# Input weights scaled by two engines, and a new order of the stages, in a gated-delta encoder layer

### What is the reference?

```python
h = rmsnorm(x, ln_pre)                                  # x (rows, 1024)
proj = h @ w_in                                         # 1024 x 4104
b_a, c_a, x_a, z_a, qkv, z_g, a_dec, b_beta = split(proj)
y_a = b_a * causal_conv3(c_a * x_a) * silu(z_a)         # 512 channels
q, k, v = split(silu(causal_conv4(qkv)))                # 4 heads of 128 each; q, k l2-normalised
g, beta = -exp(a_log) * softplus(a_dec + dt_bias), sigmoid(b_beta)
# per token: S = exp(g) (I - beta k k^T) S + beta k v^T ;  o = q^T S / sqrt(128)
y_g = rmsnorm_head(o) * silu(z_g)
y = x + rmsnorm(concat(y_a, y_g) @ w_out, ln_post)      # also: conv caches and final S
```

### What does the change do?

The second half of each of the 32 w_in pieces is scaled by ScalarE (`wca` counts it), the first half still by VectorE; what needed `wcv` now needs both. `edge` shifts each kind of projection by itself in the first and last blocks, and the inverse, its levels and the recurrence by themselves in the first and last tiles. All tables have new slots and ranks; of them only those of the loads and the projections are shown. The tables TOKENS, INVERSE, INVERSE1, LEVEL, LEVEL1, RECUR and RECUR1 are changed in the same way.

```diff
 LOAD = {
-        "wc": [-97.15, -91.6, -81.65, -67.45, -32.25, -23.35, -16.6, -16.5, -13.7, -11.75, -2.75, 0.75, 1.1, 1.45, 2.9, 5.1, 6.3, 11.8, 12.4, 12.95, 13.15, 13.75, 14, 16.75, 18.05, 21.2, 24.85, 25.4, 26.75, 28.75, 29.85, 30.4, 35.45, 36.05, 39.35, 49.65, 57.55, 58.35, 59.05, 63]}
-FIRST = {"s0": (44.5, 6), "sbs": (65.25, 3), "s3x": (81.5, 5), "osx": (83.75, 0), "so": (84.75, 0)}
-
-HEAD = {"block": [-0.25, 0, 0], "token": [-8.25, -8.25, 0], "tile": [0, 0, 0, 0, 0]}
-TAIL = {"block": [0, -0.25], "token": [0, 0], "tile": [0, -0.25, -0.25, -0.25, 0]}
-
-PAIRS = {"q": [0, 3, 4.25, 10, 17.75, 21], "g": [6.5, 8.5], "z": [5.75, 13.25], "c": [23.5, 27.75],
-         "x": [26.25, 32.25], "b": [31.25, 47]}
+        "wc": [-109.65, -92.6, -62.65, -36.15, -33.7, -28.2, -25.7, -17.6, -17, -13.85, -12.75, -12.45, -9.4, -0.55, -0.05, 0.7, 2.75, 3.45, 3.9, 4.05, 6.6, 8.55, 10.75, 12.1, 17.4, 20.55, 22.15, 25.9, 28.8, 29.5, 30.3, 30.6, 37.05, 38.6, 41.7, 51.05, 51.15, 51.6, 53.75, 58.3]}
+FIRST = {"s0": (65.25, 5), "sbs": (69.25, 2), "s3x": (80.5, 6), "osx": (83.75, 7), "so": (73, 0)}
+
+HEAD = {"token": [-7.75, -7.25, 0.5], "q": [-1.25, 0.5, 0], "g": [1.25, -0.75, -0.75], "z": [-4.5, 2.5, -0.75],
+        "c": [-0.5, 0.25, 1], "x": [-1.75, 0.25, 0.25], "b": [1, 1, 0], "inv": [0, 0.5, 0, 0, -0.25],
+        "lev": [0.25, 0, 0.5, 0, 0], "rec": [0, 0, 0, 0, 0]}
+TAIL = {"token": [0, 0], "q": [0, 0], "g": [0, -1.5], "z": [-0.5, 2], "c": [0.5, 1.25], "x": [-0.25, 0],
+        "b": [1.75, 13], "inv": [0, -0.25, -0.25, -0.25, 0], "lev": [0.5, 0, -0.25, 0, -0.25],
+        "rec": [0, -0.25, -0.75, 0, 5.5]}
+
+PAIRS = {"q": [0.25, 3, 4, 9.75, 18, 20.5], "g": [7.25, 8.25], "z": [6.25, 13.25], "c": [22.75, 28],
+         "x": [26.5, 32.25], "b": [31, 47.25]}
 
...
-AFTER = {"mm1": (0, 9), "ev": (2, 3), "hin": (-3.75, 6), "hout": (1.5, 3), "tap": (3, 6), "conv0": (4.25, 2),
+AFTER = {"mm1": (0, 9), "ev": (2, 6), "hin": (-2.5, 7), "hout": (1.25, 8), "tap": (3, 3), "conv0": (4.5, 8),
...
-        x0 = 2 * SLOTS * b + edge("block", b, nb)
-
-        def after(slot, what, stage, x):
-            add(x0 + slot + AFTER[what][0], AFTER[what][1], stage, b, x)
+        x0 = {kind: 2 * SLOTS * b + edge(kind, b, nb) for kind in PAIRS}
+
+        def after(kind, slot, what, stage, x):
+            add(x0[kind] + slot + AFTER[what][0], AFTER[what][1], stage, b, x)
 
         for kind, slots in PAIRS.items():
             for i, s in enumerate(slots):
-                add(x0 + s, 7, "mm", b, (kind, i, 0))
-                after(s, "mm1", "mm", (kind, i, 1))
-                after(s, "ev", kind + "ev", i)
+                add(x0[kind] + s, 7, "mm", b, (kind, i, 0))
+                after(kind, s, "mm1", "mm", (kind, i, 1))
+                after(kind, s, "ev", kind + "ev", i)
         for i, s in enumerate(PAIRS["q"]):
-            after(s, "hin", "hin", i)
-            after(s, "tap", "tap", i)
-            after(s, "hout", "hout", i)
-            after(s, "conv0", "conv", (i, 0))
-            after(s, "conv1", "conv", (i, 1))
-            after(s, "silu", "silu", i)
...
     for t in range(2 * nb - 1):
-        a = SLOTS * t + START + edge("tile", t, 2 * nb - 1)
+        a, lev, rec = (SLOTS * t + START + edge(kind, t, 2 * nb - 1) for kind in ("inv", "lev", "rec"))
         for stage, (slot, rank) in (INVERSE1 if t % 2 else INVERSE).items():
             add(a + slot, rank, stage, t)
         for v in range(1, NLEV + 1):
             for stage, slots in (LEVEL1 if t % 2 else LEVEL).items():
-                add(a + slots[v - 1], 2, stage, t, v)
+                add(lev + slots[v - 1], 2, stage, t, v)
         for stage, (slot, rank) in (RECUR1 if t % 2 else RECUR).items():
             late = 7 if t == 0 and stage in ("yadd", "yst") else 0
             if stage[:-1] in ("out", "ysq"):
-                add(a + slot, rank, stage[:-1], t, int(stage[-1]))
+                add(rec + slot, rank, stage[:-1], t, int(stage[-1]))
             else:
-                add(a + slot + late, rank, stage, t)
+                add(rec + slot + late, rank, stage, t)
     return [e[3:] for e in sorted(out)]
...
-        def wdone(i):
-
-            return 2 * i if i <= 32 else 32 + i
-
-        WALL = wdone(40)
+        WALL = 40
 
         class Once:
...
-                    w.wait_ge(s["wcv"], wdone(i - NSTG + 1))
+                    w.wait_ge(s["wcv"], i - NSTG + 1)
+                    w.wait_ge(s["wca"], min(i - NSTG + 1, 32))
                     e.dma_start(out=wstage(i), in_=src).then_inc(s["d_w%d" % (i % NSTG)], 16)
...
                     c = CHUNK[kind][k] + hf
-                    w.wait_ge(s["wcv"], 8 * WBLK.index(c // 4) + 8)
+                    w.wait_ge(s["wcv"], 4 * WBLK.index(c // 4) + 4)
+                    w.wait_ge(s["wca"], 4 * WBLK.index(c // 4) + 4)
...
-                if st == "xsq":
+                if st == "wc" and i < 32:
+                    _, dst, k = wpiece(i)
+                    w.wait_ge(s["d_w%d" % (i % NSTG)], 16 * (i // NSTG + 1))
+                    e.activation(out=dst[:, 1, :], in_=half(wstage(i), 1, 512), func=AF.Copy,
+                                 scale=lnpre_t[:, k + 1:k + 2]).then_inc(s["wca"], 1)
+                elif st == "xsq":
                     w.wait_ge(s["d_x"], 16 * (b + 1))
...
                     if k is None:
                         e.tensor_copy(out=dst, in_=wstage(i)).then_inc(s["wcv"], 1)
                     else:
-                        for j in range(2):
-                            e.tensor_scalar(out=dst[:, j, :], in0=half(wstage(i), j, 512), scalar1=lnpre_t[:, k + j:k + j + 1],
-                                            scalar2=None, op0=ALU.mult).then_inc(s["wcv"], 1)
+                        e.tensor_scalar(out=dst[:, 0, :], in0=half(wstage(i), 0, 512), scalar1=lnpre_t[:, k:k + 1],
+                                        scalar2=None, op0=ALU.mult).then_inc(s["wcv"], 1)
```

More of the change, by code:

```diff
@@ L66 @@
 NSTG = 5
[L68 to L71, removed]
+TOKENS = {"xsq": (-5, 0.5, 1), "hb": (11.25, 3.75, 7), "xt": (15.25, 3.25, 2), "hT": (14, 7.5, 7),
+          "cm": (35.75, 5.75, 3), "dexp": (42.75, 2.25, 0), "ctw": (27.5, 0.5, 1), "cbl": (29.75, 2.5, 1),
+          "xrs": (9, 17.25, 0), "ab": (25, 22.5, 7), "abe": (26, 25, 6), "gexp": (29, 7, 0), "gg": (29.25, 4.75, 7),
+          "tiny": (30.75, 2.5, 3), "egx": (31.75, 4, 0)}
@@ L72 @@
 SINGLE = ("xrs", "ab", "abe", "gexp", "gg", "tiny", "egx", "ctw", "cbl")
-AFTER = {"mm1": (0, 9), "ev": (2, 3), "hin": (-3.75, 6), "hout": (1.5, 3), "tap": (3, 6), "conv0": (4.25, 2),
-         "conv1": (5, 2), "silu": (8.25, 6), "xtap": (0.5, 5), "xconv": (3.75, 0), "mixa": (4.5, 2), "uh": (46, 4),
-         "tq": (48.25, 7)}
+AFTER = {"mm1": (0, 9), "ev": (2, 6), "hin": (-2.5, 7), "hout": (1.25, 8), "tap": (3, 3), "conv0": (4.5, 8),
+         "conv1": (5, 0), "silu": (8.25, 7), "xtap": (1.5, 8), "xconv": (4.25, 1), "mixa": (4.75, 8), "uh": (42, 1),
+         "tq": (31.25, 4)}
@@ L78 @@
 START = 47
[L79 to L101, removed]
+INVERSE = {"qsq": (-7.1, 5), "kv": (-1.5, 0), "ksq": (0.7, 1), "nrm": (1.3, 3), "gtn": (1.65, 5), "kk": (-6.5, 1),
+           "gts": (3.65, 1), "kd": (4.15, 3), "vs": (4.65, 6), "q0": (4.75, 8), "kq": (7.85, 8), "t0": (6.35, 6),
+           "q0t": (7, 1), "p0": (7.35, 5), "attn": (8.25, 6), "fa": (6.85, 7), "mg": (23.95, 7), "mge": (24.35, 4),
+           "mx": (27.45, 7), "mxe": (27.6, 0)}
@@ new lines @@
+INVERSE1 = {"qsq": (-1.55, 5), "kv": (-2.4, 2), "ksq": (2.9, 1), "nrm": (4, 3), "gtn": (5, 5), "kk": (3, 1),
+            "gts": (5.35, 1), "kd": (11.05, 7), "vs": (6.15, 6), "q0": (7.2, 3), "kq": (11.9, 1), "t0": (11, 6),
+            "q0t": (10, 6), "p0": (10.35, 2), "attn": (13.6, 8), "fa": (12.15, 7), "mg": (23.35, 4),
+            "mge": (23.25, 7), "mx": (25.7, 7), "mxe": (24.95, 7)}
+LEVEL = {"lv": (8.5, 10.75, 15.5, 18.25, 20.25, 22.75), "lve": (8.75, 13.25, 17.5, 20.5, 22, 23.5)}
+LEVEL1 = {"lv": (10.75, 12.5, 13.5, 14.5, 16.75, 20.5), "lve": (11.75, 14.25, 16, 16.25, 19.75, 21.75)}
@@ new lines @@
+RECUR = {"s1k": (24.7, 7), "r": (26.1, 1), "s1q": (31.65, 8), "ov": (33.25, 8), "s2": (30.75, 1), "z": (32, 5),
+         "s3": (32.85, 1), "os": (35.25, 1), "sbf": (32.95, 0), "osq": (37.25, 6), "osr": (37.75, 1),
+         "ff": (38.1, 2), "fin": (41.05, 0), "mix": (41.95, 5), "out0": (44.65, 1), "out1": (45.6, 1),
+         "ysq0": (43.55, 5), "ysq1": (46.05, 4), "yss": (44.45, 2), "yrs": (46.7, 3), "yn": (47.35, 7),
+         "yadd": (48.35, 3), "yst": (46.8, 3)}
+RECUR1 = {"s1k": (27, 1), "r": (29.1, 4), "s1q": (32.45, 8), "ov": (34.4, 8), "s2": (32.35, 6), "z": (34.05, 5),
+          "s3": (35.8, 5), "os": (38, 1), "sbf": (37.2, 5), "osq": (39.2, 6), "osr": (40.05, 0), "ff": (39.65, 1),
+          "fin": (42.2, 0), "mix": (42.85, 5), "out0": (44.55, 3), "out1": (46.3, 8), "ysq0": (43.5, 8),
+          "ysq1": (45.75, 6), "yss": (46.8, 6), "yrs": (44.1, 0), "yn": (50.85, 7), "yadd": (56, 3),
+          "yst": (41.95, 3)}
```

(36 more changed lines are left out.)

### What does the profiler show before the change?

The page is one execution under the profiler, slowest core; times in us unless marked ns, Lnnn a source line. Parts: engine busy times, 40 slices in busy tenths (PEclk is TensorE's granted clock), DMA queues, the critical chain, the costliest instruction groups (busy, mean ns, idle before and its releaser), DMA issues.

```text
span 1802.3 us, 67118 instructions; the slowest of 8 cores (1791.6 to 1802.3 us)
## 1 busy us (share of the span) xinstructions
PE 1684.6 (93%) x22268; PEld 1323.5 (73%) x22268; DVE 1602.9 (89%) x3891; ACT 1290.1 (72%) x3012; POOL 950.6 (53%) x1485
## 2 busy tenths in 40 slices
PE   1689999999999999999999999999999999999983
PEld 1567777777787777777877787778777777787761
DVE  3689999999999999999999999999999899999972
ACT  2557777777777777777777777777777777787641
POOL 1144566555555665555556555555566565555551
PEclk9789999999999999999999999999999999999986
DMA  8832223332332233323222333232223322322122
GB/s 266 254 113 72 49 72 84 84 73 72 84 73 56 66 84 84 72 72 84 72 61 67 84 84 73 72 84 72 58 64 84 84 72 72 84 73 60 38 59 67
DMA packets 46091, 148.73 MB, mean 83 GB/s; under 512 B 5428, under 2 KB 11192, under 8 KB 45752
## 3 DMA queue, kind: packets, MB, share of 16 engines
q1 hardware_dynamic: 36392, 110.35, 19.5%
q0 software_dynamic: 9360, 34.08, 11.5%
HBM read 108.50 MB, written 35.92 MB: 80 GB/s over the span
## 4 chain that ended last, share of the span: by engine, by line
PE 61%; ACT 12%; issue 10%; DVE 9%; DMA 4%; POOL 1%; ACTq 1%; SPq 0%; DVEq 0%; POOLq 0%
PE ps_pP L587 33%; PE ps_pT L779 6%; PE ps_pO L779 4%; ACT sb_GTi L830 4%; PE ps_pL L668 3%; ACT sb_pq L890 2%; PE ps_pT L683 2%; DVE sb_accq L991 2%; PE ps_pP L578 2%; DVE sb_hb L953 2%; ACT sb_accq L849 2%; ACT L872 2%; PE ps_pL L673 1%; PE ps_pS L731 1%; DVE sb_vs L1053 1%
## 5 line engine op out<-in xcount | busy, mean ns | idle before, releaser
L587 PE MATMUL ps_pP<-sb_hT,sb_w_in_bf 128*128 128x256 bf16 (+1 forms) x8448 | 999.8, 274 | 27.4 <-ACT sb_pre L839 12.7
L587 PEld LDWEIGHTS ps_pP<-sb_hT,sb_w_in_bf 128*128 128x128 bf16 x8448 | 798.9, 99 | 127.2 <-issue 33.7
L991 DVE SCALAR_TENSOR_TENSOR sb_accq<-sb_pre,sb_prm,sb_accq 128x256 f32<-128x256 f32 (+1 forms) x1188 | 527.6, 507 | 34.5 <-ACT sb_accq L849 32.4
L890 ACT CAST sb_pq<-ps_pL 128x512 bf16<-128x512 f32 (+1 forms) x325 | 179.2, 551 | 44.3 <-PE ps_pL L673 43.5
L839 ACT COPY sb_pre<-ps_pP 128x512 f32<-128x512 f32 (+1 forms) x198 | 117.6, 594 | 102.3 <-PE ps_pP L587 101.6
L849 ACT ACTIVATE sb_accq<-sb_pre,sb_prm 128x256 f32<-128x256 f32 (+1 forms) x396 | 182.3, 521 | 6.2 <-ACT sb_pre L839 0.4
L1290 POOL TENSOR_TENSOR sb_rstd<-sb_va,sb_pw 128x1 f32<-128x1 f32 x65 | 35.8, 550 | 233.8 <-DVE sb_va L1128 233.8
L1282 POOL TENSOR_TENSOR sb_ff<-sb_fb,sb_pw 128x4 f32<-128x4 f32 x65 | 71.7, 1103 | 156.1 <-DVE sb_fb L1116 156.1
L1242 POOL TENSOR_TENSOR sb_qsq<-sb_qkvT 128x512 bf16<-128x512 bf16 x65 | 67.7, 1042 | 136.9 <-ACT sb_qkvT L856 136.9
L856 ACT ACTIVATE sb_qkvT<-sb_accq 128x512 bf16<-128x512 f32 (+1 forms) x198 | 126.1, 637 | 7.3 <-DVE sb_accq L991 4.5
L796 ACT ACTIVATE sb_hb<-sb_xt 128x1024 bf16<-128x1024 f32 x65 | 68.7, 1057 | 63.1 <-DMA sb_xt<-xp 57.6
(11 more groups left out here) (190 smaller groups left out, 3558.3 us busy)
## 6 DMA issues: line engine op xcount, KB each, us to landing
sb_xt<-xp SPq DMA_DIRECT2D x32, 1024.0 KB, 7.7
sb_xres<-xp POOLq DMA_DIRECT2D x64, 512.0 KB, 6.1
yp<-sb_xres SPq DMA_DIRECT2D x64, 512.0 KB, 3.0
sb_cb<-rows SPq DMA_DIRECT2D x32, 512.0 KB, 4.2
sb_xres<-w_in SPq DMA_DIRECT2D x14, 512.0 KB, 8.3
sb_yt<-w_in SPq DMA_DIRECT2D x6, 512.0 KB, 8.1
sb_stA<-w_in SPq DMA_DIRECT2D x6, 512.0 KB, 8.3
sb_stB<-w_in SPq DMA_DIRECT2D x6, 512.0 KB, 7.1
```

The costliest lines, as they stand in the source:

```text
L587: ins = e.matmul(bank(kind, b, k)[:, hf * nt(b):(hf + 1) * nt(b)], lhsT=w_in_bf[:, kk, c * 128:(c + 1) * 128], rhs=hT[b % 2][:, kk, 0:nt(b ...
L890: e.copy(out=pq[x % 2][:, 0:n].rearrange("p k h i -> p (k h i)"), in_=pL[:, 0:256 * n]).then_inc(s["lqe"], 1)
L991: e.scalar_tensor_tensor(out=av[:, c], in0=pv[:, c, :, j:j + ln], scalar=cqw_t[:, c0 + c, j:j + 1], in1=av[:, c], op0=ALU.mult, op1=ALU.ad ...
```

### How long did it take before?

| | |
|---|---|
| timed runs | 1803.35, 1924.11 and 1968.78 us (median 1924.11) |
| profiled execution | 1803.88 us, span of its slowest core 1802.3 us |
| spans of the 8 cores | 1791.6 to 1802.3 us, mean granted TensorE clock 0.972 to 0.980 |
| TensorE busy | 1684.6 us (93%), 22268 products |
| VectorE busy | 1602.9 us (89%) |
| ScalarE busy | 1290.1 us (72%) |
| GpSimd busy | 950.6 us (53%) |
| DMA | 148.73 MB, 83 GB/s over the span |

### What was expected?

TensorE was taken to bound the kernel through the middle, leaving gain only at the edges: 1803.35 - 4 (head) - 1 (tail) = 1798 us, range 1785 to 1812.

### Did it help?

Change in run time: +0.21%.

| | before | changed |
|---|---|---|
| median of 18 timed runs | 1801.94 us | 1806.79 us |
| lowest | 1799.21 us | 1803.18 us |
| ratio | 1 | 1.0021, 95% interval [1.0014, 1.0029] |
| spans of the 8 cores, profiled execution | 1791.6 to 1802.3 us | 1792.4 to 1805.1 us |
| TensorE, VectorE, ScalarE busy, slowest core | 1684.6, 1602.9, 1290.1 us | 1681.2, 1574.2, 1311.0 us |

The change makes the kernel slower by about 0.2%, some 4 us. Executions in which one die ran at a lower clock are left out of every ratio here, though the medians contain them.

The account below looks back on a forecast made before the run.

Parts of the forecast that it names:

- The head, 4 us of gain: From 0 to 150 us: moving 32 scalings of 0.48 us, 15.4 us, from VectorE to ScalarE gains 4 us.
- The other way that the prediction named: Waiting scalings on ScalarE hold back evictions, new order opens middle waits: 5 us head, 0.8 per tile pair, 1834 us.
- The middle, under 2 us either way: 200 to 1700 us: TensorE idle about 15 in 1,500 us; new ranks and slots move under 2 us either way.
- The tail, 1 us of gain: Last 60 us: own shifts for the last tiles and a later last B projection gain perhaps 1 us.

### Why was the prediction wrong?

The prediction was 1798 us, 5 us less than before, as a sum of 4 us gained in the head, at most 2 either way in the middle and 1 gained in the tail. The kernel became slower instead: 1806.8 against 1801.9 us, ratio 1.0021 [1.0014, 1.0029]. The time lies in the range of 1785 to 1812, and within 2%, which had a chance of 0.93; the direction missed.

**The main cause.** What costs is the part of the change meant to relieve VectorE: the second half of each weight piece on ScalarE. The new order of stages with both halves on VectorE took 0.9999 of before [0.9990, 1.0008]; with the halves shared it takes 1.0021 [1.0014, 1.0029]. The same sharing in the old order took 1.0060 [1.0047, 1.0073], 11 us. ScalarE takes its work in order, and the traces show two effects of that. A staging buffer is free only when both halves are scaled: in the old order ScalarE stood 7.3 us before the exponentials of the first tile with four landed pieces behind them, and the DMA share from 40 to 45 us fell from 1.00 to 0.15. And the evictions that TensorE waits for stand behind the scalings: in the changed kernel TensorE stood for up to 5.5 us of the head that way. With 13 pieces back on VectorE, nearly all of them pieces whose ScalarE half had come 4 to 11 us behind VectorE's, the old order took 1.0018 [1.0009, 1.0028]; with 13 whose halves had mostly come together it took 1.0058 [1.0045, 1.0071]. How the loss divides between held buffers and held evictions is not shown, as the 13 pieces take part in both.

**The head, 4 us of gain: the step that failed.** The 15.4 us of scalings taken from VectorE were real (its busy time fell by 28.7 us in the whole run on the slowest core, of it 17.7 in the first 150 us). The prediction credited them as time gained and put the work that ScalarE took on at nothing in its sum. But its own rows said that the scalings wait for transfers, 8.9 us for one buffer alone. VectorE was idle between pieces, so relieving it could bring little, and tying each buffer and each eviction to one more engine's list had a price. The fifth tile's output (tile 4, near 250 us) came 1.5 us later in the changed kernel, and 2.7 us earlier with the new order alone, medians of the cores in one execution each: the order earned part of the forecast, and the sharing cost some 4 us in the head, more than that. The timed runs agree, 0.9999 against 1.0021.

**The other way that the prediction named** was that ScalarE's scalings wait for transfers and hold back the evictions behind them. The traces show this: ScalarE stood 12.0 us before scalings for their transfers in the first 130 us of the changed kernel (mean of the cores), and the idle time of TensorE that ended with an eviction of the q projection grew on the slowest core from 12.7 to 22.7 us. They show the reverse as well, which the prediction did not have: scalings held back behind other work, and the loads held back by them. It put the head's part at 5 us, near the 4 found, and added 0.8 us per pair of tiles in the middle, which did not come.

**The middle, under 2 us either way.** Close, and slightly too small: the stretch from tile 4 to tile 60 took 2.3 us less, 1436.0 instead of 1438.3. It is the new tables' doing, as the new order alone shows it too (1435.7).

**The tail, 1 us of gain.** From tile 60 to 64 the changed kernel took 87.6 us instead of 84.7, a loss of 2.9, where the new order alone lost 1.1. As both have the same tail, the loss is known no better than as 1 to 3 us. The shifts for the last blocks and tiles seem to help: with them put back the kernel took 1.0035 of before [1.0023, 1.0047] and those four tiles 89.4 us, though the interval overlaps that of the changed kernel. So what was credited to the shifts is probably there, and the new tables take more than that away. How the loss is divided among the tables was not tried.

**Why the new order alone, ahead at most points of the run, is not faster.** Over the runs that its ratio uses, the mean of the eight cores' spans is 1796.4 us against 1797.8, but the mean of the slowest core's 1801.7 against 1801.8. The metric follows the slowest core, and the cores differ somewhat more among themselves in the new order (standard deviation 3.3 us against 2.7).

**What stays open.** Beside the division between held buffers and held evictions: with the sharing in the old order, tiles 4 to 60 took 1441 to 1443 us in four kernels instead of 1438.3, though no stage there was changed; in the new order nothing like it is seen (1436.0 against 1435.7). That is most of the 1.0018 that is left with the late halves given back. And in the new order giving four late pieces back to VectorE brought 1.0008 [0.9998, 1.0017], while the last of the 40 pieces did not come sooner (109.6 us against 109.7); moving three scalings ahead of the exponentials brought nothing (1.0022 [1.0003, 1.0042]).

### What carries over to other kernels?

Sharing one conversion between two in-order engines ties each staging buffer to the later of them, and puts the conversions before whatever else the second engine has to do. Before doing it, look at where the stream of loads waits: if the engine to be relieved waits for transfers itself, there is little to relieve, and the second engine's longest wait can become a gap in the stream. If it must be shared, give the second engine only pieces that land when its list has no long wait ahead of them and no urgent eviction behind.

Where the edge of a schedule carries small shifts, test it against the same tables without them; the shifts may pay and the tables not.

### What did the runs show of the hardware?

The granted clock of TensorE falls in the head from 2.4 to 1.2 GHz in spells while it starves: on core 1 of the kernel before it is 0.50 from 35 to 50 us, where TensorE is busy for 0, 1.67 and 2.94 us of each 5, and in the old order with the scalings shared but 13 pieces given back to VectorE it is 1.00 over the same 15 us with 0, 1.87 and 3.44 us busy. In the 5 us ahead of that TensorE had been busy for 0.75 and 0.94 us. So nearly the same work got one level or the other, and single heads differ from core to core by several microseconds (the fifth tile's output at 247.1 to 254.3 us in one execution). A change of 2 us in a head cannot be read from one trace; it needed the timed runs.
